# Expert stage of a hybrid trunk layer: queries and scores of all eight heads one behind another at its beginning

## The chip, the cores and the metric

One Trainium2 chip, 8 cores, one launch. Each core computes 128 of the 1024 tokens and reads all weights it needs itself; the cores exchange nothing. The metric is the device time of the slowest core in microseconds (us). Engines: TensorE (PE in the profile; its weight loads are PEld), VectorE (DVE), ScalarE (ACT), GpSimd (POOL) and the queue that only issues transfers (SP).

## What is computed

The layer is: norm, one input projection, window attention and a state-space mixer, output projection, residual; then the expert retrieval `peer` below, residual; then a gated per-layer embedding. The change lies in `peer`, which takes the normed stream `h`:

```python
def peer(h, w_q, sub_keys, u_tab, v_tab):
    q = (h @ w_q).reshape(b, L, PEER_HEADS, 2, PEER_HALF)             # 8 heads, 2 halves of 128
    s = jnp.einsum('bshkd,hknd->bshkn', q, sub_keys)                  # 128 keys for each half
    s_top, i_top = lax.top_k(s, PEER_TOPK)                            # best 16 of each half
    cand = (s_top[..., 0, :, None] + s_top[..., 1, None, :]).reshape(b, L, PEER_HEADS, 256)
    sc, pos = lax.top_k(cand, PEER_TOPK)                              # best 16 pairs
    idx = i1 * PEER_N_KEYS + i2                                       # i1, i2: the keys of a pair
    gate = jax.nn.softmax(sc, axis=-1)
    ...                                                               # for each token and each of 8 x 16 experts:
    act = jax.nn.gelu(einsum('thkd,td->thk', u_tab[idx], h)) * gate
    out = einsum('thk,thkd->td', act, v_tab[idx])
```

## The kernel before

All engines run a list of instructions of their own, written out by hand, in order; semaphores are the only ties between them. There are three stages, prefix (0 to some 340 us), mix (to some 466 us) and peer (from there on, `peer_stage`). What follows is of the peer stage.

**Slots and rounds.** For each of the 128 tokens of a core, 8 heads times 16 experts are 128 slots. A slot is one expert per token: POOL gathers 128 rows of 8 KB (u and v of an expert behind one another) by an indirect DMA (`gather`, line 1680) into one of 8 places of the ring `rows` (`RING = 8`). DVE makes the dot product of the u half with `h` (`dot`, L1999). Slots go in rounds of four (`ROUNDS`; the last 12 slots are rounds of one): after the dots of a round ACT applies gelu (L1864), DVE multiplies by the gate (`weigh`, L2005), ACT writes four diagonal matrices (L1869), and PE adds diagonal times v half to `expert_acc` (L1789, two halves of 512 columns, in the profile 4 matmul records a slot). The place of a slot is free for slot + 8 when both its dot (`dotted`) and its matmuls (`multiplied`) are done: POOL waits for both ahead of each gather from slot 8 on.

**Queries and scores.** `queries(head)` (L1747) is 16 matmuls of 128 columns, 32 records; ACT copies the result out (`keep_query`, L1834); `scores(head)` (L1768) is two more matmuls with the keys; ACT copies them out, scaled (`keep_score`, L1840). `queries` waits until the query ahead of it is kept, `scores` until its query is kept and the scores ahead of it are. Head 0's queries are made at the end of the mix stage (L1719). With `AHEAD = 2`, head 1 follows at the beginning of this stage, then `begin_sum` (L1761, starts `expert_acc` with the residual), and heads 2 to 7 are asked in rounds 0, 4, 8, 12, 16 and 20 (`ASKED`): `queries` ahead of the round's products on PE, `scores` behind them; on ACT `keep_query` behind the round's diagonals and `keep_score` behind the diagonals of the next round.

**Routing.** DVE turns scores into expert numbers in three steps (`ROUTE`), head 0 and the first step of head 1 ahead of round 0, the others in the rounds of `ROUTED`: the second step of head 1 (`best_pairs`) behind the `weigh` of round 0, its third behind that of round 1, those of heads 2 to 7 two to four rounds behind the query's round.

**What ACT does at a head's first round.** Ahead of the gelu of rounds 0, 4, 8, ... it waits for the head's best scores (`topped`), makes the softmax's exponentials (L1860) and calls gelu once on a dummy (L1862); each of the two comes with a table load. DVE's `finish_gate` and `weigh` of round 0 wait for these.

**Weights.** The query weights lie in four chunks of 2 MB, two heads in each, and the gate's in two more, loaded by SP (L145) during the mix stage. The change touches neither these loads nor `PIECES`, by which ACT and DVE split the gate weights in rounds 22 to 29.

Of the kernel before, what the change touches and what calls it, by code (L numbers as in the profile page):

```python
# [928 lines left out]
PEER_HEADS = 8  # L929
# [663 lines left out]
def peer_stage(nc, program, a, const, stream, gate_acc, experts, x1, x_t, x_parts, gated, x2, out_dram, stored, x_t_kept, x1_made):  # L1593

    name = "peer"
    with ExitStack() as memory:
# [126 lines left out]
        def tensor(pe):  # L1723
# [15 lines left out]
            def queries(head):  # L1739

                c = QUERY_CHUNK + head // 2
                stream.wait(pe, c)
                if head >= 1:
                    pe.wait_ge(query_kept, head)
                for s in two:
                    for k in range(KD):
                        mm = pe.matmul(query_acc[:, head % 2, s, :], stream.tile(c, 2 * (head % 2) + s, k), x_t[:, k, :],  # L1747
                                       start=(k == 0), stop=(k == KD - 1))
                mm.then_inc(queried, 1)
# [21 lines left out]

            pe.wait_ge(experts.arrived, experts.all)
            scores(0)
            for head in range(1, AHEAD):
                queries(head)
                scores(head)
            begin_sum()
            for n, slots in enumerate(ROUNDS):
                if n in ASKED:
                    queries(ASKED[n])  # L1780
                for slot in slots[:LAST - slots[0]]:
                    if slot == TOP:
                        embed()

                    pe.wait_ge(diagonal_made, slot + 1)
                    if slot in APART:
                        pe.wait_ge(values_gathered[APART.index(slot)], 16)
                    for half in two:
                        mm = pe.matmul(expert_acc[:, half, :], diagonal[:, slot % DIAGONALS, :],  # L1789
                                       rows[:, slot % RING, D + half * HALF:D + (half + 1) * HALF],  # L1790
                                       start=False, stop=(slot == LAST - 1))
                        if slot == LAST - 1:
                            mm.then_inc(summed, 1)
                    if slot < LAST - 1:
                        mm.then_inc(multiplied, 1)
                if n in ASKED:
                    scores(ASKED[n])
            pe.wait_ge(ple_kept, 1)
            first, last = range(KD // 2), range(KD // 2, KD)
            turn_x2(0)  # L1800
# [19 lines left out]
        def scalar(act):  # L1820
# [9 lines left out]
            def keep_query(head):  # L1830
                act.wait_ge(queried, head + 1)
                if head >= 2:
                    act.wait_ge(scored, head - 1)
                act.activation(query[:, head % 2, :, :], query_acc[:, head % 2, :, :], ACT.Copy).then_inc(query_kept, 1)  # L1834
# [10 lines left out]
                kept = act.activation(query[:, 0, s, :], acc, ACT.Copy)  # L1845
            kept.then_inc(query_kept, 1)
            keep_score(0)
            for head in range(1, AHEAD):
                keep_query(head)
                keep_score(head)  # L1850
            for n, slots in enumerate(ROUNDS):
                first, end = slots[0], slots[-1] + 1
                if first == 2 * TOP:
                    act.wait_ge(ple_made, 1)
                    act.activation(ple, flat(gate_acc[:, :, :]), ACT.Copy).then_inc(ple_kept, 1)
                if first % TOP == 0:

                    head = first // TOP
                    act.wait_ge(topped, head + 1)
                    act.activation(gate[:, head * TOP:(head + 1) * TOP], total[:, head, :], ACT.Exp, bias=neg_top[:, head:head + 1],  # L1860
                                   accum_out=denom[:, head:head + 1]).then_inc(exped, 1)
                    act.activation(x1_squares[:, 0:1], const.ones[:, 0:1], ACT.Gelu_apprx_tanh)  # L1862
                act.wait_ge(dotted, end)
                act.activation(hidden[:, first:end], hidden[:, first:end], ACT.Gelu_apprx_tanh).then_inc(activated, 1)  # L1864
                act.wait_ge(weighted, n + 1)
                for slot in slots[:LAST - first]:
                    if slot >= DIAGONALS:
                        act.wait_ge(multiplied, slot - DIAGONALS + 1)
                    act.activation(diagonal[:, slot % DIAGONALS, :], const.identity, ACT.Copy,  # L1869
                                   scale=active[:, slot:slot + 1]).then_inc(diagonal_made, 1)  # L1870
                if n in ASKED:
                    keep_query(ASKED[n])
                if n - 1 in ASKED:
                    keep_score(ASKED[n - 1])
                if n in PIECES:
                    half, piece = PIECES[n]

                    act.wait_ge(queried, PEER_HEADS)
                    stream.wait(act, GATE_CHUNK + half)
                    for k in range(2 * piece, 2 * piece + 2):  # L1880
                        ins = act.activation(gate_high[half][:, k, :], stream.place(GATE_CHUNK + half)[:, k, :], ACT.Copy,
                                             scale=experts.ple_gain[:, k:k + 1])
                    ins.then_inc(gate_split, 1)
# [355 lines left out]
```

## Time and profile before

| | |
|---|---|
| median of 3 runs | 908.59 us (906.57 to 908.90) |
| the profiled execution's own time | 911.53 us |
| span of its slowest core, 6 | 909.9 us (the other cores 902.2 to 909.2) |
| PE, DVE, ACT, POOL busy on core 6 | 768.6, 570.5, 292.6, 178.3 us |
| DMA | 212.9 MB, mean 234 GB/s |
| granted PE clock, share of full | 0.930 on core 6 |

The profile page is of core 6. A row of a group of instructions names the line, engine, operation, out <- in, the count and what ended the engine's idle time ahead of it. Times of rows of the timeline are microseconds from the span's start.

### The profile page before, as it was taken

The numbers are of one execution on the slowest core, as the hardware profiler recorded it, in microseconds if no ns is written. First come the engines' busy times: TensorE is split into PE (matmuls) and PEld (weight loads), VectorE is DVE, ScalarE is ACT, GpSimd is POOL, SyncE is SP. The second block draws the span as 40 slices with busy tenths as digits, with TensorE's granted clock in tenths as the row PEclk, the third lists the DMA queues.
The fourth block names the chain that finished last, engine by engine and source line by source line (L and its number), as shares of the span: only waits on it lengthen the run. The fifth ranks groups of instructions, "written<-read, shape, count | busy, mean of one in ns | idle before, by whom it ended". The sixth has DMA issues, their size and how long they took to land.

```text
span 909.9 us, 10162 instructions; the slowest of 8 cores (902.2 to 909.9 us)
## 1 busy us (share of the span) xinstructions
PE 768.6 (84%) x3078; PEld 506.4 (56%) x3078; DVE 570.5 (63%) x1016; ACT 292.6 (32%) x536; POOL 178.3 (20%) x176
## 2 busy tenths in 40 slices
PE   7999999999999999999990779577868677667777
PEld 6678888888888757657770335243424234223325
DVE  5577585675766637778945665555655565575454
ACT  6244341321313137677611121121212021322423
POOL 0307000000000000000012333334234333243330
PEclk9999999999999999999996869898888889788899
DMA  7713721111200599998999999999999999999991
GB/s 220 204 28 93 209 60 33 48 47 47 60 11 1 161 286 287 336 301 264 316 340 336 312 330 323 330 337 331 330 329 335 337 337 339 336 319 314 335 351 48
DMA packets 31990, 212.93 MB, mean 234 GB/s; under 512 B 4560, under 2 KB 6192, under 8 KB 12352
## 3 DMA queue, kind: packets, MB, share of 16 engines
q0 software_dynamic: 20096, 138.04, 45.9%
q1 hardware_dynamic: 11696, 74.23, 25.8%
q8 instruction: 26, 0.43, 0.2%
q14 instruction: 28, 0.23, 0.1%
q10 hardware_dynamic: 144, 0.00, 0.0%
HBM read 211.69 MB, written 0.57 MB: 233 GB/s over the span
## 4 chain that ended last, share of the span: by engine, by line
PE 52%; DMA 25%; DVE 9%; issue 7%; ACT 4%; POOL 2%; DVEq 0%; ACTq 0%; SPq 0%; POOLq 0%
DMA peer_rows<-in_peer_uv,peer_expert 24%; PE prefix_odd_banks L393 12%; PE banks L393 11%; PE peer_expert_acc L1789 9%; PE prefix_sums L549 3%; DVE peer_rows L1999 3%; PE banks L1111 2%; PE prefix_turn L511 2%; PE banks L1130 2%; PE banks L1132 2%; PE banks L1131 2%; POOL peer_rows L1680 2%; PE banks L424 2%; DVE split_input L1485 1%; DMA prefix_w_raw<-in_w_xbc 1%
## 5 line engine op out<-in xcount | busy, mean ns | idle before, releaser
L1789 PE MATMUL peer_expert_acc<-peer_rows,peer_diagonal 128*128 128x512 f32 x508 | 266.4, 684 | 122.3 <-ACT peer_diagonal L1869 122.3
L1789 PEld LDWEIGHTS peer_expert_acc<-peer_rows,peer_diagonal 128*128 128x128 f32 x508 | 108.8, 221 | 272.7 <-issue 272.7
L1680 POOL DMA_INDIRECT peer_rows<-in_peer_uv,peer_expert x126 | 142.1, 1128 | 491.9 <-DVE peer_expert L1939 234.4
L1999 DVE SCALAR_TENSOR_TENSOR peer_rows<-peer_rows,peer_h 128x1024 f32<-128x1024 f32 x128 | 155.0, 1225 | 121.9 <-DMA peer_rows<-in_peer_uv,peer_expert 119.3
L1864 ACT ACTIVATE peer_hidden<-peer_hidden 128x4 f32<-128x4 f32 (+1 forms) x41 | 8.4, 205 | 298.6 <-DVE peer_rows L1999 298.6
L393 PE MATMUL banks<-split_input,prefix_w_hi 128*128 128x512 f32 x320 | 89.1, 399 | 3.7 <-DVE split_input L734 1.7
L393 PE MATMUL prefix_odd_banks<-split_input,prefix_w_hi 128*128 128x512 f32 x320 | 90.3, 404 | 0.0
L780 DVE SCALAR_TENSOR_TENSOR prefix_conv<-prefix_padded,prefix_taps,prefix_conv 128x1024 f32<-128x1024 f32 x60 | 77.1, 1285 | 6.3
L393 PEld LDWEIGHTS banks<-split_input,prefix_w_hi 128*128 128x128 f32 x320 | 59.4, 189 | 18.9 <-issue 5.4
L393 PEld LDWEIGHTS prefix_odd_banks<-split_input,prefix_w_hi 128*128 128x128 f32 x320 | 60.2, 190 | 15.8 <-issue 2.0
L393 PE MATMUL banks<-split_input,prefix_w_lo 128*128 128x512 f32 x160 | 50.7, 398 | 0.1
L393 PE MATMUL prefix_odd_banks<-split_input,prefix_w_lo 128*128 128x512 f32 x160 | 50.7, 398 | 0.0
L1869 ACT ACTIVATE peer_diagonal<-const_identity,peer_active 128x128 f32<-128x128 f32 x127 | 41.5, 391 | 19.0 <-DVE peer_active L2005 19.0
L610 ACT ACTIVATE prefix_w_hi<-prefix_w_raw 128x1024 fp32r<-128x1024 f32 x20 | 21.2, 1058 | 70.4 <-PE prefix_odd_banks L393 40.6
L648 ACT ACTIVATE prefix_conv<-prefix_conv 128x1024 f32<-128x1024 f32 x16 | 17.0, 1061 | 67.7 <-DVE prefix_conv L780 67.6
L393 PEld LDWEIGHTS prefix_odd_banks<-split_input,prefix_w_lo 128*128 128x128 f32 x160 | 30.3, 190 | 7.3
L393 PEld LDWEIGHTS banks<-split_input,prefix_w_lo 128*128 128x128 f32 x160 | 30.0, 188 | 7.6 <-issue 0.5
L1485 DVE TENSOR_TENSOR split_input<-stream,mix_high 128x2048 fp32r<-128x2048 f32 x14 | 31.6, 2285 | 1.1 <-ACT mix_high L1324 1.1
L761 DVE TENSOR_TENSOR prefix_padded<-prefix_odd_banks,prefix_rstd 128x1024 f32<-128x1024 f32 x10 | 12.2, 1225 | 28.5 <-PE prefix_odd_banks L393 28.3
L1324 ACT ACTIVATE mix_high<-stream 128x2048 fp32r<-128x2048 f32 x14 | 26.1, 1914 | 8.5 <-PE banks L1132 8.5
L1111 PE MATMUL banks<-stream,halo_h 128*128 128x512 f32 x64 | 28.5, 595 | 0.0
L388 POOL DMA_DIRECT2D prefix_square<-scratch_sums x4 | 2.2, 541 | 132.7 <-ACT prefix_staging L689 129.5
(385 smaller groups left out, 1099.4 us busy)
## 6 DMA issues: line engine op xcount, KB each, us to landing
stream<-in_w_stream SPq DMA_DIRECT2D x19, 2048.0 KB, 15.4
prefix_w_raw<-in_w_xbc SPq DMA_DIRECT2D x24, 512.0 KB, 3.7
mix_fifth<-in_w_stream SPq DMA_DIRECT2D x4, 2048.0 KB, 11.3
prefix_staging<-in_x_t SPq DMA_DIRECT2D x8, 512.0 KB, 6.3
prefix_square<-scratch_sums POOLq DMA_DIRECT2D x4, 512.0 KB, 5.2
peer_rows<-in_w_stream SPq DMA_DIRECT2D x1, 2048.0 KB, 21.6
peer_rows<-in_peer_uv,peer_expert POOLq DMA_INDIRECT x126, 11.5
prefix_kv_apart<-in_w_stream SPq DMA_DIRECT2D x1, 1280.0 KB, 11.2
```

The source lines that it names most:

```text
L393: mm = pe.matmul(bank(n)[:, half * HALF:(half + 1) * HALF], w[:, order(n) % 2, k * P:(k + 1) * P], h[:, k, half * HALF:(half + 1) * HALF], ...
L424: mm = pe.matmul(banks[:, b, :], halo_h[:, k, b * P:(b + 1) * P], kv_weights[k], start=(k == 0), stop=(k == KD - 1))
L549: pe.matmul(sums[:, slot, :], b_nat[:, c, g, :], x_scaled[:, j % 2, c, :], start=(c == 0), stop=(c == OWN - 1))
L610: act.activation(w_hi[:, order(n) % 2, :], w_raw[:, n % RAW, :], ACT.Copy).then_inc(high, 1)
L780: ins = dve.scalar_tensor_tensor(out=out, in0=source[:, k:k + count], scalar=tap[:, k:k + 1], in1=out, op0=ALU.mult, op1=ALU.add)
L1111: mm = pe.matmul(banks[:, o % 2, :], halo_h[:, k, P:], stream.columns(c, k), start=(k == 0), stop=(k == KD - 1))
L1324: act.activation(high_part(c, half), stream.place(c)[:, HALVES[half], :], ACT.Copy).then_inc(high_made, 1)
L1485: dve.tensor_tensor(stream.rest(c)[:, half, :], stream.place(c)[:, half, :], high_part(c, i).bitcast(F32), ALU.subtract).then_inc(rest_mad ...
L1680: pool.indirect_dma_start(rows[:, slot % RING, :], None, a["peer_uv"], bass.IndirectOffsetOnAxis(ap=expert[:, slot:slot + 1], axis=0)).the ...
L1789: mm = pe.matmul(expert_acc[:, half, :], diagonal[:, slot % DIAGONALS, :], rows[:, slot % RING, D + half * HALF:D + (half + 1) * HALF], st ...
L1869: act.activation(diagonal[:, slot % DIAGONALS, :], const.identity, ACT.Copy, scale=active[:, slot:slot + 1]).then_inc(diagonal_made, 1)
L1999: dve.scalar_tensor_tensor(out=u, in0=u, scalar=1.0, in1=h[:], op0=ALU.mult, op1=ALU.mult, accum_out=hidden[:, slot:slot + 1]).then_inc(do ...
```

## The change

On PE and on ACT the loop ahead of the rounds goes over all heads in place of head 1 alone, and the calls inside the rounds go. `begin_sum` stays behind the loop. `AHEAD`, `ASKED`, `ROUTED`, `PIECES`, DVE's order, POOL's and SP's are as before.

```diff
@@ def tensor(pe)
             pe.wait_ge(experts.arrived, experts.all)
             scores(0)
-            for head in range(1, AHEAD):
+            for head in range(1, PEER_HEADS):
                 queries(head)
                 scores(head)
             begin_sum()
             for n, slots in enumerate(ROUNDS):
-                if n in ASKED:
-                    queries(ASKED[n])
                 for slot in slots[:LAST - slots[0]]:
...
                     if slot < LAST - 1:
                         mm.then_inc(multiplied, 1)
-                if n in ASKED:
-                    scores(ASKED[n])
@@ def scalar(act)
             keep_score(0)
-            for head in range(1, AHEAD):
+            for head in range(1, PEER_HEADS):
                 keep_query(head)
                 keep_score(head)
             for n, slots in enumerate(ROUNDS):
...
-                if n in ASKED:
-                    keep_query(ASKED[n])
-                if n - 1 in ASKED:
-                    keep_score(ASKED[n - 1])
```

## Rows read from the trace of the kernel before

**Rows 1.** One stretch, core 6: busy us (count) PE, PEld, DVE, ACT, POOL; PEclk, DMA share, GB/s.

```profile
485.00:890.00 405.00, 288.81 (x698) 132.18 (x699) 233.22 (x567) 86.68 (x233) 139.42 (x122) 0.86 0.99 330
```

**Rows 2.** Costliest group of the page: busy, mean ns | idle before, and its releaser.

```profile
L1789 PE MATMUL peer_expert_acc<-peer_rows,peer_diagonal 128*128 128x512 f32 x508 | 266.4, 684 | 122.3 <-ACT peer_diagonal L1869 122.3
```

**Rows 3.** Timeline of head 1 ahead of round 0: start us, us, engine, line.

```profile
468.42 3.74 PE L1747 MATMUL peer_query_acc<-x_t,peer_rows 128*128 128x128 f32 x32
472.26 0.38 ACT L1834 ACTIVATE peer_query<-peer_query_acc 128x256 f32<-128x256 f32 x1 [3.04 <-PE peer_query_acc L1747]
472.89 0.68 PE L1768 MATMUL peer_score_acc<-experts_keys,peer_query 128*128 128x128 f32 x4 [0.74 <-ACT peer_query L1834]
473.41 1.88 PE L1761 MATMUL peer_expert_acc<-y,const_identity 128*128 128x512 f32 x4
473.68 0.47 ACT L1840 ACTIVATE peer_score<-peer_score_acc,peer_root 128x256 f32<-128x256 f32 x1 [1.04 <-PE peer_score_acc L1768]
```

**Rows 4.** Timeline of SP: issue of the last query chunk, then two gate chunks.

```profile
447.76 14.84 SPq L145 DMA_DIRECT2D stream<-in_w_stream  x3
```

**Rows 5.** Transfers issued in 447 to 449 us, the last query chunk: KB, us to landing.

```profile
stream<-in_w_stream SPq DMA_DIRECT2D x1, 2048.0 KB, 24.5
```

**Rows 6.** Timeline around rounds 0 and 1, of ACT, PE and POOL.

```profile
481.86 1.28 ACT L1860 ACT_TABLE_LOAD   x1 [7.71 <-DVE peer_neg_top L1960]
484.87 0.20 ACT L1862 ACTIVATE peer_x_squares<-const_ones 128x1 f32<-128x1 f32 x1
499.05 0.20 ACT L1864 ACTIVATE peer_hidden<-peer_hidden 128x4 f32<-128x4 f32 x1 [13.98 <-DVE peer_rows L1999]
500.35 10.09 PE L1789 MATMUL peer_expert_acc<-peer_rows,peer_diagonal 128*128 128x512 f32 x16 [21.48 <-ACT peer_diagonal L1869]
504.88 1.46 POOL L1680 DMA_INDIRECT peer_rows<-in_peer_uv,peer_expert  x1 [21.09 <-DVE peer_rows L1999]
510.61 0.20 ACT L1864 ACTIVATE peer_hidden<-peer_hidden 128x4 f32<-128x4 f32 x1 [9.26 <-DVE peer_rows L1999]
511.77 7.10 PE L1789 MATMUL peer_expert_acc<-peer_rows,peer_diagonal 128*128 128x512 f32 x16 [0.89 <-ACT peer_diagonal L1869]
514.50 0.94 POOL L1680 DMA_INDIRECT peer_rows<-in_peer_uv,peer_expert  x1 [1.94 <-PE peer_expert_acc L1789]
```

**Rows 7.** Gathers issued at 482.82 (slot 7), 504.88 (slot 8), 823.70 (slot 108): us to landing.

```profile
peer_rows<-in_peer_uv,peer_expert POOLq DMA_INDIRECT x1, 26.4
peer_rows<-in_peer_uv,peer_expert POOLq DMA_INDIRECT x1, 8.6
peer_rows<-in_peer_uv,peer_expert POOLq DMA_INDIRECT x1, 7.3
```

**Rows 8.** Timeline: dots of slots 7 and 107, begun at their landing; issue of slot 108.

```profile
509.28 1.22 DVE L1999 SCALAR_TENSOR_TENSOR peer_rows<-peer_rows,peer_h 128x1024 f32<-128x1024 f32 x1 [1.54 <-DMA peer_rows<-in_peer_uv,peer_expert]
...
823.70 0.93 POOL L1680 DMA_INDIRECT peer_rows<-in_peer_uv,peer_expert  x1 [6.13 <-PE peer_expert_acc L1789]
826.56 1.23 DVE L1999 SCALAR_TENSOR_TENSOR peer_rows<-peer_rows,peer_h 128x1024 f32<-128x1024 f32 x1 [0.46 <-DMA peer_rows<-in_peer_uv,peer_expert]
```

**Rows 9.** Two short stretches, columns as in Rows 1.

```profile
470.00:475.00 5.00, 4.26 (x28) 3.28 (x27) 3.64 (x22) 0.86 (x2) 1.03 (x1) 1.00 1.00 347
...
500.00:505.00 5.00, 4.65 (x6) 2.10 (x7) 4.31 (x12) 1.35 (x5) 0.12 (x1) 0.50 1.02 339
```

**Rows 10.** Timeline of PE: the products of round 3, and of rounds 8 and 12.

```profile
538.20 9.94 PE L1789 MATMUL peer_expert_acc<-peer_rows,peer_diagonal 128*128 128x512 f32 x16 [3.17 <-ACT peer_diagonal L1869]
...
603.91 7.11 PE L1789 MATMUL peer_expert_acc<-peer_rows,peer_diagonal 128*128 128x512 f32 x16 [2.98 <-ACT peer_diagonal L1869]
...
653.91 7.03 PE L1789 MATMUL peer_expert_acc<-peer_rows,peer_diagonal 128*128 128x512 f32 x16
```

**Rows 11.** Slot 55, issued at 651.28: us to landing; then the issue of slot 56.

```profile
peer_rows<-in_peer_uv,peer_expert POOLq DMA_INDIRECT x1, 11.6
...
657.82 1.72 POOL L1680 DMA_INDIRECT peer_rows<-in_peer_uv,peer_expert  x1 [5.61 <-PE peer_expert_acc L1789]
```

## The prediction, before the changed kernel was run

> **What bounds the kernel now.** Read the split of the span first, then who waits for whom, then single rows. From 485 to 890 us, nearly half of the span, the DMA engines are busy 0.99 of the time at 330 GB/s, while PE is busy 289 of 405 us, DVE 233 and ACT 87 [rows 1]. A gather brings 128 rows of 8 KB, 1.049 MB, so at this rate one takes 1.049 / 0.330 = 3.18 us, and 128 of them 407 us: the gathers alone fill the stage. PE's largest group is 266 us of products, ahead of which it stood idle for 122 us, all of it for ACT's diagonals [rows 2]: PE waits for data here, it does not set the pace. What the reader has to see is that the expert stage is a ring of 8 places served by a saturated DMA. Moving PE and ACT work about changes nothing as long as the next gather is issued before the queue of earlier ones runs dry; a time without a gather in the queue is lost for good, since the later slots don't run faster for it than their 3.18 us.
>
> So I ask of each edit only this: when is a gather issued, against when the one ahead of it lands? How early that has to be can be read at slot 108. It was issued at 823.70, 2.9 us before DVE began the dot of slot 107 at its landing (826.56) [rows 8], and landed 7.3 us after its issue, at 831.0 [rows 7], so 4.4 us behind slot 107: 1.3 us more than a transfer takes. An issue needs 7.3 us to landing however short the queue is, and so has to lie 7.3 - 3.18 = 4.1 us before the landing of the slot ahead. At slot 8 this is only just so: slot 7 landed at 482.82 + 26.4 = 509.2, slot 8 was issued at 504.88, 4.3 us before, and landed 8.6 us later, at 513.5 [rows 6 to 8]. The beginning of the stage has no slack.
>
> **The change, part by part.**
>
> *Six heads moved ahead of round 0, on PE.* Head 1 shows the cycle. Its queries begin at 468.42 and take 3.74 us; ACT copies them out at 472.26 in 0.38; the scores begin at 472.89, and the next work of PE, begin_sum, at 473.41 [rows 3]. A head therefore takes 473.41 - 468.42 = 4.99 us, of which PE works 4.3: each head's scores wait for ACT's copy, and the queries of the next head don't start ahead of them. Six more heads are 6 x 4.99 = 29.9 us, from 473.41 to 503.35, with begin_sum behind them (1.72 us at PE's pace, to 505.1). Their weights don't hold them up: the last query chunk was issued at 447.76 and had landed by 472.3 [rows 4, 5], and head 6, its first user, comes at 493. The clock stays at its upper level under just this pattern (granted 1.00 from 470 to 475 us) [rows 9].
>
> *The same heads on ACT.* The last scores, head 7's, begin at 472.89 + 29.9 = 502.8; the copy comes 0.79 behind and takes 0.47 [rows 3], so ACT leaves the loop at 504.1. Before, it was free at 474.15.
>
> *What is queued behind that on ACT.* This is the part that a look at PE alone misses. Head 0's exponentials, with a table load on either side and the dummy gelu, ran from 481.86 to 485.07 in ACT's idle time [rows 6], 3.21 us. They are in the program behind the loop, so now they run from 504.1 to 507.3, and only then the gelu of round 0, whose dots are long done: at 507.3 in place of 499.05 [rows 6]. Also queued behind this: DVE's finish_gate and weigh of round 0, and behind those the second routing step of head 1 and the dots of round 1. From a gelu's begin to the round's first product it is 511.77 - 510.61 = 1.16 us in round 1 [rows 6]. So PE begins round 0 at 508.5, 8.1 us later than at 500.35.
>
> *When gather 8 goes out.* It needs slot 0 multiplied. At full clock it follows the round's first product by 514.50 - 511.77 = 2.73 us (round 1); at half clock by 504.88 - 500.35 = 4.53 us (round 0) [rows 6], where the granted clock was 0.50 [rows 9]. PE now stands still for 508.5 - 505.1 = 3.4 us ahead of round 0 in place of 21.5. Which level it has then is open: ahead of round 3 it was idle for 3.17 us and its 16 products took 9.94; ahead of round 8 for 2.98 us and they took 7.11 [rows 10]. Gather 8 is issued at 511.2 (full) to 513.0 (half), 2.0 to 3.8 us after the queue has run dry at 509.2. No row shows a gather issued into an empty queue; the nearest are the 7.3 us and, at this very place, 8.6 us [rows 7]. Slot 8 lands at 511.2 + 7.3 = 518.5 to 513.0 + 8.6 = 521.6, against 513.5: **5.0 to 8.1 us later, I take 6.5**, the middle, as both the clock and the latency can go either way. The Trainium skill (DMA: Bandwidth & Descriptors, Anatomy of one DMA) puts a transfer issued by GpSimd at about 2.0 us plus its bytes at 436 GB/s, which for 1.049 MB would be 4.4 us, and slot 8 would land at 515.6 to 517.4, 2.1 to 3.9 us late; the trace's shortest here is 7.3 us, and the sum goes by the trace.
>
> *Behind slot 8.* Gathers 9 to 11 follow 1.7 us apart at full clock, quicker than they land, and the queue fills. Round 1 is late as well, through DVE, but by less than the landings are, and its gathers are issued with some 8 us in hand. From slot 8 on, the whole chain runs as before, 6.5 us later.
>
> *What the rounds lose.* Rounds 0, 4, 8, 12, 16 and 20 lose 3.73 us of queries and 0.6 of scores each on PE, 26 us in all, and on ACT 0.8 us. I cost this at nothing: PE waited in nearly all of them. In round 8 it had finished its queries and then stood for 2.98 us; only in round 12 did the products begin with no idle time ahead [rows 10], and there slot 56 was issued at 657.82, still 5.1 us before slot 55 landed at 651.28 + 11.6 = 662.9 [rows 11], so earlier would not have helped. What it can cost is clock: those queries came right ahead of the products and kept PE warm. A round that starts at half clock issues its first gather 4.53 - 2.73 = 1.8 us later, and 5.1 - 4.1 = 1.0 us of that is covered at round 12, the worst of the four from 8 on. I take nothing and bound it by 0.8 us a round.
>
> *Sum.* The profiled execution's 911.53 us becomes 918.0; it stands 2.9 above the median of the runs, 908.59, from which I count: 908.6 + 6.5 = **915.1 us**. Its own range, from the bounds, is 913.1 to 917.5.
>
> **The rivals.**
> - *An empty queue answers faster.* With no other transfer about, the 7.3 us could shrink to POOL's 0.94 us of issue and a transfer's 3.18, so 4.1 us. Slot 8 would land at 515.3 to 517.1, 1.8 to 3.6 us late: 908.6 + 2.7 = 911.3 us. For it: slot 108 still had 2.9 us of slot 107 ahead of it. Against: were it so, slot 108 would have landed right behind slot 107, 6.1 us after its issue and not 7.3. The Trainium skill's fit for such a transfer (DMA: Bandwidth & Descriptors, Anatomy of one DMA), 4.4 us, is of the same order as these 4.1; by it the median would be 908.6 + 3.0 = 911.6.
> - *PE is the bound, and gets 26 us back.* Then the stage shortens by what leaves the rounds, to 908.6 - 26 = 882.6 us at the most. It would need PE without idle time in the rounds; it has 122 us [rows 2], and what can be had is 1.3 us at single slots such as 108.
> - *The delay is handed back.* Slots 8 to 127 take 3.18 us each at a mean of 330 GB/s, but the stretch at 470 us ran at 347 [rows 9]. If the queue, once refilled, ran at 347, 1.049 / 0.347 = 3.02 us a slot, 6.5 us would be back within 40 slots: 908.6 us. Against: nothing makes it run faster after a late start than after an early one.
> - *Cold rounds.* Rounds 8, 12, 16 and 20 each start at half clock and lose 0.8 us beyond what is covered, 3.2 us: 918.3 us. The Trainium skill (TensorE: Matmul & The Clock Gate, HAM oscillation) describes just this, PE waiting for DMA in each turn and starting each burst throttled; round 3 here agrees, with 9.94 us for 16 products after 3.17 us of idle time. What speaks against a price is the lead of the gathers.
>
> **Chances.** Forecast 0.72; empty queue answers faster 0.10; handed back 0.08; cold rounds 0.07; PE the bound 0.03. The predicted time is the likeliest case's. A measurement of this kernel tells 0.3%, 2.7 us, from no change. Slower by more: forecast, cold rounds and over half of the first rival, 0.85. Within: the handed back and the rest of the first, 0.12. Faster: 0.03. The range goes from 911.0 (most of the empty queue's case) to 918.5 (cold rounds).
>
> **What would show it.** In the changed kernel's timeline: heads every 4.99 us up to some 503 us, with granted clock 1.00; ACT's table load for the exponentials at some 504; the first products at 508.5 in place of 500.35; gather 8 at 511 to 513; a hole in the GB/s between 509 and 517 us that the kernel before doesn't have; slot 8's landing at 518.5 to 521.6; then the same spacing of landings to the end. Wrong would be: heads that take less than 4.99 us or overlap, exponentials ahead of the loop, a landing less than 7 us after an issue into an empty queue, or a rate behind slot 12 above 330 GB/s.

## The result, and the profile after

The changed kernel takes 924.15 us (median of 4 runs, 921.68 to 924.52) against 907.58 us (905.92 to 908.9, 4 runs) before: a ratio of 1.0177, 95% interval 1.0162 to 1.0192. That is 16.6 us slower. The prediction was 915.1 us with a range of 911.0 to 918.5: the sign was right, the size wrong by 9 us, and the time lies outside the range. In some executions the cores of a die are granted a lower clock and the kernel runs some per cent longer; the medians and means by die below leave these out, and in the first set of experiments only dies with all four cores granted 0.925 or more are used (called undisturbed).

The profiled execution of the changed kernel took 924.02 us. Its slowest core is core 4, of die 1 (before, it was core 6). The page of core 4, the first line and the costliest group, which answers to [rows 2]:

```profile
span 922.5 us, 10162 instructions; the slowest of 8 cores (908.3 to 922.5 us)
...
L1787 PE MATMUL peer_expert_acc<-peer_rows,peer_diagonal 128*128 128x512 f32 x508 | 272.5, 697 | 117.3 <-ACT peer_diagonal L1865 117.3
```

On this core the products take 6 us more than on core 6 before and wait 5 us less: nothing in the rounds accounts for 16.6 us. The windows of core 4 (columns as in [rows 1]) say where to look:

```profile
485.00:890.00 405.00, 286.46 (x647) 127.85 (x648) 227.01 (x555) 87.03 (x225) 141.51 (x122) 0.84 0.94 318
470.00:475.00 5.00, 4.26 (x38) 4.10 (x38) 3.64 (x23) 0.86 (x2) 1.04 (x1) 1.00 1.03 351
...
505.00:510.00 5.00, 4.21 (x30) 3.41 (x29) 0.00 (x0) 1.32 (x3) 0.00 (x0) 1.00 0.12 51
510.00:520.00 10.00, 6.92 (x13) 2.84 (x12) 6.76 (x18) 4.08 (x10) 1.60 (x1) 0.83 0.00 0
520.00:525.00 5.00, 5.00 (x12) 2.01 (x11) 4.07 (x12) 1.48 (x5) 4.09 (x3) 1.00 0.74 262
```

Over the stage the DMA's share fell from 0.99 to 0.94 and the rate from 330 to 318 GB/s. Most of this is one hole, from 507 to 521 us, in which nothing at all was moved.

**The chain at the start, on an undisturbed core.** Core 0 of the changed kernel, timeline of all engines, against [rows 3, 6]:

```profile
503.50 1.88 PE L1761 MATMUL peer_expert_acc<-y,const_identity 128*128 128x512 f32 x4
503.76 0.47 ACT L1836 ACTIVATE peer_score<-peer_score_acc,peer_root 128x256 f32<-128x256 f32 x1 [1.04 <-PE peer_score_acc L1768]
504.25 1.28 ACT L1856 ACT_TABLE_LOAD   x1
507.26 0.20 ACT L1858 ACTIVATE peer_x_squares<-const_ones 128x1 f32<-128x1 f32 x1
507.37 0.19 ACT L1860 ACTIVATE peer_hidden<-peer_hidden 128x4 f32<-128x4 f32 x1
508.46 15.86 PE L1787 MATMUL peer_expert_acc<-peer_rows,peer_diagonal 128*128 128x512 f32 x32 [3.08 <-ACT peer_diagonal L1865]
512.03 1.28 POOL L1680 DMA_INDIRECT peer_rows<-in_peer_uv,peer_expert  x1 [28.43 <-PE peer_expert_acc L1787]
```

The heads follow each other every 5.05 us (4.99 forecast), the exponentials stand behind the last of them with no idle time, and begin_sum, table load, first product and gather 8 lie within 0.3 us of the forecast times. On all four cores of die 0 the first product came 40.23 to 40.25 us after head 1's queries began (508.5 - 468.42 = 40.1 forecast).

**What the forecast did not have.** The same heads on core 4:

```profile
478.96 3.74 PE L1747 MATMUL peer_query_acc<-x_t,stream 128*128 128x128 f32 x32
485.89 0.38 ACT L1830 ACTIVATE peer_query<-peer_query_acc 128x256 f32<-128x256 f32 x1 [6.20 <-remote]
486.53 1.20 PE L1768 MATMUL peer_score_acc<-experts_keys,peer_query 128*128 128x128 f32 x4 [3.83 <-ACT peer_query L1830]
487.51 4.82 PE L1747 MATMUL peer_query_acc<-x_t,mix_fifth 128*128 128x128 f32 x32
...
513.75 15.84 PE L1787 MATMUL peer_expert_acc<-peer_rows,peer_diagonal 128*128 128x512 f32 x32 [3.08 <-ACT peer_diagonal L1865]
518.14 1.60 POOL L1680 DMA_INDIRECT peer_rows<-in_peer_uv,peer_expert  x1 [33.85 <-DVE peer_rows L1991]
```

Head 3's queries begin on time, but ScalarE's copy of them follows 485.89 - 478.96 = 6.93 us later, not 3.89. The trace names no engine of this core as what released it ("remote"). The scores and the next queries then run slowly (1.20 and 4.82 us in place of 0.68 and 3.74), and first product and gather 8 come 5 to 6 us later than on core 0. Windows around it, first core 4, then core 0 (columns as in [rows 1]):

```profile
482.50:486.40 3.90, 0.19 (x2) 0.00 (x1) 3.07 (x13) 0.38 (x1) 1.48 (x2) 1.00 0.95 330
486.40:490.00 3.60, 3.47 (x17) 3.50 (x18) 2.23 (x8) 0.47 (x1) 0.00 (x0) 0.53 1.00 348
...
482.50:486.40 3.90, 3.61 (x32) 3.64 (x33) 2.96 (x17) 0.51 (x2) 0.97 (x1) 1.00 0.97 334
486.40:490.00 3.60, 2.81 (x25) 2.65 (x25) 1.39 (x3) 0.86 (x2) 0.00 (x0) 1.00 1.00 341
```

In the stretch before 486.4 us TensorE of core 4 shows 0.19 us of work where core 0's shows 3.61, while DVE and the transfers go on as usual. After that the granted clock was near the lower level (0.53 in the mean). ScalarE's waits have this row on core 4 (total us, times, longest), the like with 6.3 to 6.6 us on cores 5 to 7, and none on the cores of die 0:

```profile
ACT peer_query L1830 <- remote: 6.2, 1, 6.2
```

I call this the stall. With it the first product came 44.8 to 46.5 us after head 1's queries. In the kernel before this distance was 28.7 to 31.9 us on the eight cores, 30.6 in the mean; and core 6, on which the whole sum was made, had the 31.9.

### The profile page after: what moved, and what is told of

Read it like the earlier page. It is cut to its first block, busy times and chain, and to the rows that moved or that the text cites. A ratio compares the mean times of both kernels' runs of the same rounds, so it can differ in the third digit from the quotient of the medians.

```text
span 922.5 us, 10162 instructions; the slowest of 8 cores (908.3 to 922.5 us)
## 1 busy us (share of the span) xinstructions
PE 776.5 (84%) x3078; PEld 507.2 (55%) x3078; DVE 571.3 (62%) x1016; ACT 294.1 (32%) x536; POOL 180.8 (20%) x176
## 3 DMA queue, kind: packets, MB, share of 16 engines
q0 software_dynamic: 20096, 138.04, 44.8%
## 4 chain that ended last, share of the span: by engine, by line
PE 55%; DMA 22%; DVE 8%; issue 7%; ACT 5%; POOL 2%; another core or an unknown queue 1%; DVEq 0%; ACTq 0%; POOLq 0%
DMA peer_rows<-in_peer_uv,peer_expert 21%; PE prefix_odd_banks L393 12%; PE banks L393 11%; PE peer_expert_acc L1787 10%; PE prefix_sums L549 3%; PE peer_query_acc L1747 2%; PE banks L1111 2%; DVE peer_rows L1991 2%; PE banks L1130 2%; PE banks L1131 2%; PE banks L1132 2%; PE prefix_turn L511 2%; POOL peer_rows L1680 2%; PE banks L424 2%; DVE split_input L1485 1%
## 5 line engine op out<-in xcount | busy, mean ns | idle before, releaser
L1787 PE MATMUL peer_expert_acc<-peer_rows,peer_diagonal 128*128 128x512 f32 x508 | 272.5, 697 | 117.3 <-ACT peer_diagonal L1865 117.3
L1787 PEld LDWEIGHTS peer_expert_acc<-peer_rows,peer_diagonal 128*128 128x128 f32 x508 | 110.7, 225 | 279.2 <-issue 279.1
L1680 POOL DMA_INDIRECT peer_rows<-in_peer_uv,peer_expert x126 | 145.4, 1154 | 501.6 <-DVE peer_expert L1931 236.0
L610 ACT ACTIVATE prefix_w_hi<-prefix_w_raw 128x1024 fp32r<-128x1024 f32 x20 | 21.2, 1058 | 69.3 <-PE prefix_odd_banks L393 40.6
L393 PEld LDWEIGHTS prefix_odd_banks<-split_input,prefix_w_lo 128*128 128x128 f32 x160 | 30.1, 188 | 7.2
L1485 DVE TENSOR_TENSOR split_input<-stream,mix_high 128x2048 fp32r<-128x2048 f32 x14 | 31.6, 2286 | 1.1 <-ACT mix_high L1324 1.1
```

Source lines behind the costliest of these rows:

```text
L393: mm = pe.matmul(bank(n)[:, half * HALF:(half + 1) * HALF], w[:, order(n) % 2, k * P:(k + 1) * P], h[:, k, half * HALF:(half + 1) * HALF], ...
L610: act.activation(w_hi[:, order(n) % 2, :], w_raw[:, n % RAW, :], ACT.Copy).then_inc(high, 1)
L1485: dve.tensor_tensor(stream.rest(c)[:, half, :], stream.place(c)[:, half, :], high_part(c, i).bitcast(F32), ALU.subtract).then_inc(rest_mad ...
L1680: pool.indirect_dma_start(rows[:, slot % RING, :], None, a["peer_uv"], bass.IndirectOffsetOnAxis(ap=expert[:, slot:slot + 1], axis=0)).the ...
```

## The experiments

Theory A: the loss is the late first product (and with it gather 8), its size the length of ScalarE's and TensorE's chain ahead of it. Theory B: the rounds lose by what was taken from them. Theory C: a part of it is the stall, and it belongs to the burst of heads. "First product" below is always its distance from the begin of head 1's queries, which takes out that cores enter the stage at different times. The three sets of kernels, and the last kernel, ran on four different chips, each beside the kernel before.

**First set: how many heads, and where the exponentials stand.** `again` is the changed kernel.

From the kernel before, for `ahead6` (`ahead7` has 7 for 6), in the programs of TensorE and ScalarE:

```diff
-            for head in range(1, AHEAD):
+            for head in range(1, 6):
...
-                if n in ASKED:
+                if ASKED.get(n, 0) >= 6:
```

`exp_first`, from the changed kernel, in ScalarE's program:

```diff
             for head in range(1, PEER_HEADS):
                 keep_query(head)
                 keep_score(head)
+                if head == 3:
+                    exponentials(0)
```

The call ahead of round 0 goes, and the other heads' exponentials stay where they were.

> The changed kernel once more, unaltered. In its first profile the four cores of one die lost 4.7 to 5.2 us around head 3's query copy (ScalarE's copy came 3.1 us late, then half clock), and the other die lost nothing there. If that stall belongs to the burst, it is there again, 3 us and more on a die, and the ratio is again 1.016 to 1.019. If it was a chance event of one execution, the eight cores all have their first product of round 0 at 40.1 us after the queries of head 1 begin, and the slowest core's span falls by some 5 us, to about 917.

> Heads 1 to 5 go at the beginning (before: 1; changed: 1 to 7), heads 6 and 7 stay in rounds 16 and 20. Theory A, the start chain: at 4.99 us a head ScalarE leaves the loop at 494.1 in the time of the kernel before and has the exponentials and the dummy done by 497.3, ahead of the gelu of round 0 at 499.05; the first product comes 30 us after head 1's queries as in the slowest-starting core of before, +1.5 at most on the others: 907.5 to 911 us. Theory B, the rounds lose by what is no longer in them: four of six heads moved give four sixths of the 16.6 us, 918.6 us. Theory C, the stall of a die comes with every burst past head 3: it uses up the slack of the chain and adds about 5 us: 912 to 914 us.

> Heads 1 to 6 at the beginning, head 7 stays in round 20. Theory A: ScalarE leaves the loop 4.99 us later than with five heads, at 499.1, exponentials until 502.3, first product 35.1 us after head 1's queries, against 28.7 to 31.9 before: +3.2 to +6.4, 911 to 914 us. Theory B: five sixths of 16.6 us, 921.4 us. Theory C: A's delay and the stall on top, 916 to 919 us.

> The changed kernel, but ScalarE computes head 0's exponentials and its dummy gelu (3.2 us with two table loads) right behind the copy of head 3's scores, where they overlap with the scores' rhythm, and not behind all eight heads. If the exponentials queued behind the heads are part of the delay, the first product comes 3.2 us earlier, 36.9 us after head 1's queries, and the time is 924.15 - 3.2 = about 921 us. If the three microseconds only push the following heads back (the copies of head 4 wait for them), nothing is gained: 924 us. If the delay at the start costs nothing, 924 us too, with a first product that comes earlier.

Measured, on undisturbed dies without the stall (all of die 1): the mean span of a core, and the first product on the profiled cores without a stall.

| kernel | cores | mean span us | first product us |
|---|---|---|---|
| before | 12 | 901.4 | (not profiled here) |
| heads 1 to 5 ahead | 4 | 903.2 | 30.1 to 30.6 |
| heads 1 to 6 ahead | 8 | 907.5 | 35.2 on the two cores at full clock, 37.2 and 37.5 on two others |
| changed, exponentials early | 16 | 907.6 | 37.0 |
| changed | 20 | 912.4 | 40.2 |

At full clock the first products are where theory A put them (30.1, 35.1, 36.9, 40.1), to 0.5 us. The spans rise with them: from 30.3 to 40.2 us is 9.9, from 903.2 to 912.4 is 9.2. Theory B wants four sixths of the loss with four of six heads moved; it is 1.8 us of 11, though the 903.2 comes from a single execution. Between the two ends ahead7 lies on the line and exp_first 2 us below it; the two don't differ in span. `exp_first` on core 6, ACT and PE:

```profile
484.25 0.47 ACT L1836 ACTIVATE peer_score<-peer_score_acc,peer_root 128x256 f32<-128x256 f32 x1 [1.04 <-PE peer_score_acc L1768]
484.74 1.28 ACT L1846 ACT_TABLE_LOAD   x1
487.75 0.20 ACT L1848 ACTIVATE peer_x_squares<-const_ones 128x1 f32<-128x1 f32 x1
487.87 0.38 ACT L1830 ACTIVATE peer_query<-peer_query_acc 128x256 f32<-128x256 f32 x1
...
504.43 0.47 ACT L1836 ACTIVATE peer_score<-peer_score_acc,peer_root 128x256 f32<-128x256 f32 x1 [1.04 <-PE peer_score_acc L1768]
504.81 0.20 ACT L1863 ACTIVATE peer_hidden<-peer_hidden 128x4 f32<-128x4 f32 x1
```

The exponentials fit exactly into the time that ScalarE waits for the next queries (the copy at 487.87 is on time), and the gelu follows the last scores at once: 3.2 us off the first product; the span fell by 4.8, more than was due. The profile of `again` had the stall on the four cores of die 0 (first product 45.3 to 47.9 us, 40.2 on die 1), as expected if it belongs to the burst, and that of `exp_first` on cores 0, 1 and 3. The times of the whole kernels say nothing in this set: the ratio to the kernel before is 1.014 with an interval of 0.970 to 1.058 for ahead7, 1.028 (0.993 to 1.064) for exp_first, and could not be formed for the other two.

**Second set: the rounds, the density, the control.** `again_b` is the changed kernel, `before_two` the kernel before with a profile from this chip.

`twice`, from the changed kernel, in TensorE's program, with the matching copies on ScalarE:

```diff
             for n, slots in enumerate(ROUNDS):
+                if n in ASKED:
+                    queries(ASKED[n], 6)
...
+                if n in ASKED:
+                    scores(ASKED[n], 6)
```

`spaced`, from the changed kernel, in keep_query for heads 2 to 7:

```diff
+                    for spare in (gated, x2):
+                        for half in two:
+                            cols = slice(half * HALF, (half + 1) * HALF)
+                            act.activation(spare[:, cols], x1[:, cols], ACT.Copy)
```

> The changed kernel once more, beside the next three. On the cores of dies at an undisturbed clock: first product of round 0 at 40.2 us after head 1's queries begin, and a span near 912 us (before: near 902). The stall that took 4.7 to 6 us on all four cores of one die in every profile with the burst so far (at the copy of head 3's queries, some 17 us after head 1's queries began) is expected once more, on one die.

> The changed kernel, but the rounds compute the queries and scores of heads 2 to 7 a second time, where the kernel before has them, and leave the second result unused: the start of the changed kernel with the rounds of the one before. Theory A (all of the loss is made at the start, and the rounds gain nothing by being freed of this work): the same spans as the changed kernel, 912 us on the cores of undisturbed dies, within 1 us; its full time as that of again_b. Theory B (the rounds are worse without this work, since it kept TensorE at full clock and busy): it takes back part of the loss, 902 to 908 us there. The rival that the rounds do gain from being freed (and the start loses more than it seems): slower than the changed kernel by 2 us or more, 914 us and up.

> The changed kernel with four idle copies of 128x512 on ScalarE ahead of each copy of a head's queries from head 2 on (some 2.5 us for the four), in which TensorE waits: the period of a head goes from 5.05 to some 7.5 us, TensorE's share of it from 0.88 to 0.59. Theory A: the first product comes 6 x 2.5 = 15 us later, 55 us after head 1's queries, and the spans grow by as much, 927 us on the cores of undisturbed dies. On the stall: if it answers to the unbroken f32 work of all cores of a die at this point, it is not there with TensorE idle two fifths of the time; if it belongs to something else (the copy on ScalarE, a transfer, the time since the start), it comes again on one die.

> The kernel before, unaltered, with a profile of its own from this chip. First product of round 0 at 28.7 to 31.9 us after head 1's queries begin, spans near 902 us on undisturbed dies. If the stall belongs to the burst, no copy of a head's queries is late by 3 us here; if it strikes any kernel, it is found at some other dense stretch of TensorE on one die.

| kernel | median us | ratio to before | first product, die 0 | die 1 | mean span of a core, die 0 | die 1 |
|---|---|---|---|---|---|---|
| before | 914.4 | | | | 909.3 | 905.7 |
| before_two | 914.8 | 0.9997 [0.998, 1.0014] | 27.6 to 30.2 | 28.0 to 31.6 | 909.6 | 905.8 |
| again_b | 930.7 | 1.0192 [1.0159, 1.0225] | 44.9 to 46.6 (stall) | 40.2 | 925.7 | 916.9 |
| twice | 928.8 (of two, 925.9 and 931.7) | | 45.0 to 45.7 (stall) | 40.6 | 924.5 | 917.3 |
| spaced | 947.4 | 1.0364 [1.0341, 1.0387] | 54.3 to 63.7 | 56.4 to 60.7 | 939.7 | 934.8 |

This set shows the sum. On die 1, without a stall, the first product moved from 29.7 to 40.2 us in the mean, +10.5, and the cores' spans grew by 916.9 - 905.7 = 11.2. On die 0, with it, it moved from 28.9 to 45.4, +16.5, and the spans by 925.7 - 909.3 = 16.4. The slowest core is on die 0, and the median grew by 16.3. The stall fell on this die, on all four of its cores, in both profiles.

`twice` brings the removed work back into the rounds (core 4, PE):

```profile
508.66 1.88 PE L1761 MATMUL peer_expert_acc<-y,const_identity 128*128 128x512 f32 x4
510.38 3.73 PE L1747 MATMUL peer_query_acc<-x_t,stream 128*128 128x128 f32 x32
513.95 7.03 PE L1789 MATMUL peer_expert_acc<-peer_rows,peer_diagonal 128*128 128x512 f32 x16
520.82 0.61 PE L1768 MATMUL peer_score_acc<-experts_keys,peer_query 128*128 128x128 f32 x4
```

Round 0's 16 products take 7.03 us behind the queries, at full clock, where without them they began at the lower level on most cores (x32 in 15.86 us on core 0 of the changed kernel). Yet the spans are those of `again_b` within 1.2 us on either die. Theory B falls, and so does its opposite: 26 us of TensorE's work in the rounds are worth nothing that can be measured here, neither there nor gone.

`spaced` on core 1, ACT and PE:

```profile
480.60 3.74 PE L1747 MATMUL peer_query_acc<-x_t,stream 128*128 128x128 f32 x32
484.49 1.15 ACT L1833 ACTIVATE gated<-y 128x512 f32<-128x512 f32 x2 [3.15 <-issue]
485.54 1.13 ACT L1833 ACTIVATE y<-y 128x512 f32<-128x512 f32 x2
486.58 0.36 ACT L1834 ACTIVATE peer_query<-peer_query_acc 128x256 f32<-128x256 f32 x1
487.20 0.68 PE L1768 MATMUL peer_score_acc<-experts_keys,peer_query 128*128 128x128 f32 x4 [2.86 <-ACT peer_query L1834]
487.72 5.37 PE L1747 MATMUL peer_query_acc<-x_t,stream 128*128 128x128 f32 x32
```

The four copies cost 2.1 us and not 2.5, so the period is 7.12 us, and 40.2 + 6 x 2.1 = 52.8 us was due. It came to 54.3 to 63.7, since TensorE now ran many heads at the lower clock (4.6 to 6.2 us for 3.74) behind its pauses: a cost that I had not counted. The spans follow the first product here too: die 0 by 58.2 - 28.9 = 29.3 and 939.7 - 909.3 = 30.4 us, die 1 by 58.8 - 29.7 = 29.1 and 29.1.

The stall is on at least one core of every profile with unspaced heads so far. In this one no copy waited for "remote", but something like it stands on one core, number 3, at head 3 again:

```profile
488.05 3.74 PE L1747 MATMUL peer_query_acc<-x_t,stream 128*128 128x128 f32 x32
493.24 1.15 ACT L1833 ACTIVATE gated<-y 128x512 f32<-128x512 f32 x2 [4.46 <-PE peer_query_acc L1747]
```

The queries show full speed, and ScalarE follows 5.19 us after their begin and not 3.89, so 1.3 us late. The pauses made the stall smaller and rarer; that they took it away is not shown. `before_two` can't speak against it: TensorE has no work at the time when it would strike.

**Third set: is the late product all there is to it?**

`half_depth`, from the changed kernel, in queries:

```diff
-                    for k in range(KD):
+                    depth = KD // 2 if head >= 2 else KD
+                    for k in range(depth):
...
-                                       start=(k == 0), stop=(k == KD - 1))
+                                       start=(k == 0), stop=(k == depth - 1))
```

`ahead5` is the first diff with 5 for 6, `ahead6_b` is ahead6 again.

> Heads 1 to 5 at the beginning, 6 and 7 in rounds 16 and 20, once more, since the first measurement was disturbed. Theory A alone: first product 30.1 us after head 1's queries on every core (before: 27.6 to 31.9), the time of the kernel before, +0.5 to +1 us. With the stall, which falls on head 3 and so is in this burst as well: 35 to 36 us on the four cores of one die, 30.1 on the other, and the time 5 to 6 us over the kernel before, when the slowest core is on the stalled die.

> Heads 1 to 4 at the beginning, 5 to 7 in rounds 12, 16 and 20. ScalarE leaves the loop 5 us earlier than with five heads, some 9 us ahead of the first gelu, so that even the stall (5 us) is used up ahead of it: first product 28 to 32 us after head 1's queries on every core, stalled or not, and the time of the kernel before within 0.3%. If the stalled die is slower for another reason than the late first product, it is 3 us or more over the kernel before all the same.

> The changed kernel, but the queries of heads 2 to 7 sum over the first half of the depth alone (x16 in place of x32 of TensorE's multiplications; the second half of the sum is left out, so their scores are others). A head's period falls by half of 3.74 us to 3.2 us, the loop ends 11.2 us earlier and the first product comes 29 us after head 1's queries, where the kernel before has it, if TensorE's multiplications are what the chain is made of: the time of the kernel before within 0.3%, if the start is the whole loss. If the rounds lose by the move, it stays 4 us or more above. On the stall: if a burst of this density draws it after its first heads in any case, one die has it again, hidden or up to 5 us; if it wants the whole work, it is gone.

| kernel | median us | ratio to before (912.6) | first product, die 0 (stall) | die 1 |
|---|---|---|---|---|
| ahead5 | 912.7 | 1.0005 [0.9981, 1.003] | 30.3 to 31.4 | 29.7 to 31.5 |
| ahead6_b | 917.0 | 1.0052 [1.0033, 1.0072] | 34.9 to 36.3 | 30.1 to 31.7 |
| half_depth | 917.1 | 1.0049 [1.002, 1.0077] | 34.4 to 37.9 | 30.5 to 32.3 |

All three had the stall on die 0. In `ahead5` it is used up in ScalarE's slack: the first product is the same on both dies, and the median doesn't move. (Its cores of die 0 spanned 2.7 us more than before, those of die 1 1.2 less, so something small may be left.) One head more, and it shows. The row of ahead6_b on core 3 (stalled), and its ACT and PE on core 4 (not):

```profile
484.98 1.19 PE L1768 MATMUL peer_score_acc<-experts_keys,peer_query 128*128 128x128 f32 x4 [4.24 <-ACT peer_query L1834]
502.04 3.47 PE L1789 MATMUL peer_expert_acc<-peer_rows,peer_diagonal 128*128 128x512 f32 x4 [3.08 <-ACT peer_diagonal L1869]
...
493.97 1.28 ACT L1860 ACT_TABLE_LOAD   x1
497.08 0.19 ACT L1864 ACTIVATE peer_hidden<-peer_hidden 128x4 f32<-128x4 f32 x1
498.18 1.41 PE L1789 MATMUL peer_expert_acc<-peer_rows,peer_diagonal 128*128 128x512 f32 x2 [3.08 <-ACT peer_diagonal L1869]
```

Its cores of die 1 spanned 906.6 us in the mean against 907.2 before, those of die 0 913.2 against 907.0: the price of five heads is that of the stalled die. `half_depth` has all eight heads at the start, but shorter: without a stall its first product is at 30.5 to 32.3 us, where the kernel before has it (29 by the heads alone), and its cores of die 1 are within 2 us. So it is the length of the chain, and not the moving of the work, that costs. With the stall, the waits for "remote" stood at the copies of head 3's queries or scores and of head 4's queries, and ended 12.6 to 17.1 us after head 1's queries began, against 17.0 to 17.5 in the changed kernel. Which of the two it keeps to, the time or the amount of work, these four cores don't settle. The last thing tried was to break the stall off with a single pause, the copies of `spaced` for head 2 alone:

```diff
                     act.wait_ge(scored, head - 1)
+                if head == 2:
+                    for spare in (gated, x2):
+                        for half in two:
...
```

> The changed kernel with the four idle copies of 128x512 on ScalarE ahead of the copy of head 2's queries alone: one pause of TensorE of 2.1 us more, 10 us after head 1's queries begin, and the dense rhythm of 5.05 us around it. If one pause breaks the stall off, no copy comes 3 us late, and the first product comes 42.3 us after head 1's queries on all cores, later by 2.1 us than on the cores without a stall before and earlier by 2 to 4 us than on those with one: the time 12 to 13 us over the kernel before, 3 to 4 us better than the changed kernel beside it would be. If the stall only wants so much work of this kind, it comes a little later or at the same head on one die, with a first product at 47 to 49 us there, 40.2 + 2.1 = 42.3 on the other: 18 to 19 us over the kernel before.

In its profile cores 4 and 5 had no stall, and a first product at 42.3 us, as due. On cores 0 to 3 a copy came 0.6 to 2.3 us late with TensorE without work, one of them (core 1) waiting for "remote"; on cores 6 and 7 a head only took longer, 5.0 and 5.4 us. The first products of these six are at 43.4 to 48.8 us. But the six had entered the stage 16 to 21 us after cores 4 and 5, four of them with 4.4 us for the queries of a head from the start, so they are no fair comparison with the other profiles, and the times of the whole kernel (942.98 us, 925.17 before) aren't either. Whether one pause shortens the stall stays open.

## Why the prediction was wrong

**Held.** That the stage is bound by gathers, and only what is issued when counts; `twice` bears it out. The cycle of a head (4.99 to 5.05 us) where no stall was. The exponentials queued behind the heads and the gelu behind them. The removed work of the rounds at nothing, and no price for rounds that start at the lower clock. "Behind slot 8 the whole chain runs as before": from slot 8's landing to the end of the span it is 395.5 us before and 394.4 after (means of the five and four cores for which the first pair of profiles gives the landing), and 392.5 and 392.2 on die 1 of the second chip. Nothing was handed back.

**The first step that failed is "a head every 4.99 us" at upper clock for six heads on every core.** It rested on head 1 and on one stretch at clock 1.00 [rows 3, 9]. On one die the burst met the stall, worth 45.7 - 40.2 = 5.5 us of first product in the profile of the result and 16.5 - 10.5 = 6 us on the second chip, and the die with it sets the median. No row of before shows it.

**The second is the term of "when gather 8 goes out", 6.5 us, by its size.** It started from an 8.1 us later first product, read on core 6. That core was the latest of the eight relative to its own start (31.9 us, the others 28.7 to 31.5), which is part of why it was the slowest. The changed chain ends at 40.2 us on every core without a stall, so on the rest it costs more: 40.2 - 30.6 = 9.6 us in the mean there, 10.5 on die 1 of the second chip. In the first pair of profiles slot 8 still landed only 6.6 us later on the die without a stall (49.9 us after head 1's queries, 43.4 before). That is the forecast's figure, but by luck: the start was 1.5 us too small, and the latency of the gather too large. On die 1 of the second chip it landed 51.5 - 41.8 = 9.7 us later. The spans of the same cores in the same profiles grew by as much, 912.0 - 905.7 = 6.3 us in the first pair and 915.3 - 905.5 = 9.8 in the second: slot 8's landing is what counts. So the term should have been about 10, from the mean of the cores, not 6.5 from the one whose page was printed.

**The sum.** On the second chip the two terms make 10.5 + 6 = 16.5 us of first product, and the median grew by 16.3. In the first pair they make 6.6 + 5.5 = 12.1 us against 924.02 - 911.53 = 12.5 between the two profiled executions. The remaining 4 us of the 16.6 lie in this, that the profiled execution of before stood 4 us above the median of its runs, and that of the changed kernel at its median; what its other executions did earlier in the stage no profile shows. The range had a slip too: the bounds of 5.0 and 8.1 us give 913.6 to 916.7, not 913.1 to 917.5.

The rows of one core, number 5 of the second chip, without a stall (before_two, then again_b): issue of slot 8, us to its landing, the last gather's issue, us to its landing.

Before:

```profile
503.18 1.46 POOL L1680 DMA_INDIRECT peer_rows<-in_peer_uv,peer_expert  x1 [17.19 <-DVE peer_rows L1999]
peer_rows<-in_peer_uv,peer_expert POOLq DMA_INDIRECT x1, 7.6
875.83 0.94 POOL L1685 DMA_INDIRECT peer_rows<-in_peer_uv,peer_expert_half  x1 [0.27 <-issue]
peer_rows<-in_peer_uv,peer_expert_half POOLq DMA_INDIRECT x1, 12.8
```

Changed:

```profile
514.85 1.97 POOL L1680 DMA_INDIRECT peer_rows<-in_peer_uv,peer_expert  x1 [28.88 <-PE peer_expert_acc L1787]
peer_rows<-in_peer_uv,peer_expert POOLq DMA_INDIRECT x1, 6.6
878.93 1.44 POOL L1685 DMA_INDIRECT peer_rows<-in_peer_uv,peer_expert_half  x1 [0.27 <-issue]
peer_rows<-in_peer_uv,peer_expert_half POOLq DMA_INDIRECT x1, 14.9
```

Slot 8 lands at 510.8 and at 521.5, 10.7 us apart, the last gather at 888.6 and 893.8, 5.2 apart. So this core got back half, but the four cores of its die in the mean nothing (392.5 and 392.2 us from slot 8's landing to the end).

**The floor of 7.3 us was none.** Slot 8's gather, issued with nothing moving (DMA share 0.00 in the microsecond before), landed after 5.5 to 8.5 us, 6.8 in the mean, on the twelve cores without a stall of the changed kernel, again and again_b; in the kernel before, with the queue not yet empty, after 7.1 to 8.6. "Less than 7 us" had been named as what would prove the step wrong, and seven of the twelve are below it. The rival "an empty queue answers faster" was right in direction, not in its 4.1 us. The Trainium skill's fit (DMA: Bandwidth & Descriptors, Anatomy of one DMA), 4.4 us, is below all of them.

**The clock of round 0** had been left open: on six of eight cores TensorE was granted the lower level at its begin, 32 records in 15.8 to 15.9 us, behind 3.08 us without work; on the other two 16 records took 7.1 us.

## What to carry to other kernels

Work may be put ahead of a latency-bound start only up to the slack of the engine that the start waits for: here ScalarE had room for four heads, stall included, and what went beyond it was paid nearly in full (10.5 us of first product for 11.2 of span, 29.1 for 29.1), while the 26 us freed in the rounds bought nothing. Anything queued behind the moved work on that engine (here two table loads and the exponentials) pays too, and fits into its waits for nothing if it is placed there. Size such a delay on all cores, and relative to each core's own start, since the page shows the one that was late anyway.

## What the runs showed of the hardware

**A pause of TensorE on a whole die.** In the profiles of the changed kernel, of again, again_b, twice, ahead5 and ahead6_b, head 3's copy came 3.0 to 3.5 us late on all four cores of one die (die 1 in the first, die 0 in the others), with TensorE without work and then near the lower clock level, and on no core of the other; the first product of the changed kernel came 4.6 to 6.4 us later for it on cores that were otherwise at full clock. DVE and the transfers went on. The one kernel that kept TensorE at work with a pause in every head, `spaced`, had at most 1.3 us of it, on one core; the kernel before has TensorE idle there, so that its profiles can't show it. That it belongs to dense work on all cores of a die is what these runs suggest, not what they show. On cores 0 and 1 of again and exp_first heads 6 and 7 took 4.44 us for 3.74 behind it, so it may have to do with the lower clock that a whole die is granted in some executions; no run here separates the two. What in the chip sets it off, and why one die and not the other, stays open, and whether it needs all four cores was not tried.

**Work that keeps the clock up can be worthless.** With the queries ahead of them the 16 products of round 0 took 7.03 us; without them they began at the lower level on six of the changed kernel's eight cores (granted 0.50 from 510 to 512 us on core 0), and the time did not change beyond 1.2 us.
